# Order of waits, splits and sigmoids in three mixers and one norm of a float32 two-block kernel

**Profiler page.** One profiled execution on the slowest core, in us unless ns is written; L12 is line 12 of the kernel. 1 busy time (PEld: TensorE's weight loads), 2 busy tenths in 40 slices (PEclk: granted clock), 3 DMA queues, 4 the chain that ended last, 5 costly groups with the idle time before them and its releaser, 6 DMA issues.

```text
span 2093.5 us, 28979 instructions
## 1 busy us (share of the span) xinstructions
PE 2059.9 (98%) x11649; PEld 1790.4 (86%) x11649; DVE 1432.5 (68%) x1822; ACT 1028.6 (49%) x1279; POOL 36.3 (2%) x78
## 2 busy tenths in 40 slices
PE   7999999999999999999999999999999999999998
PEld 7788888999888888888899998888788799998887
DVE  5887788668777677767866786455654669656454
ACT  4443544444554363445444445444644668646443
POOL 0000000000000000000000000000000010000000
PEclk9999999999999999999999999999999999999999
DMA  9787698447678748868865496654755454456652
GB/s 316 258 283 251 193 290 253 128 139 253 230 256 267 245 168 277 264 202 260 287 183 145 143 300 192 203 188 141 234 188 183 135 160 137 161 183 210 192 190 80
DMA packets 355929, 438.04 MB, mean 209 GB/s; under 512 B 9571, under 2 KB 323371, under 8 KB 355796
## 3 DMA queue, kind: packets, MB, share of 16 engines
q1 hardware_dynamic: 350592, 420.51, 61.7%
q0 software_dynamic: 4160, 14.23, 3.1%
q10 hardware_dynamic: 1044, 1.46, 0.2%
HBM read 435.05 MB, written 1.11 MB: 208 GB/s over the span
## 4 chain that ended last, share of the span: by engine, by line
PE 88%; DVE 5%; ACT 4%; issue 1%; DMA 1%; DVEq 1%; SPq 0%; ACTq 0%
PE PC L1808 7%; PE PC L1810 7%; PE PC L1809 7%; PE PA L1808 6%; PE PA L1810 6%; PE PA L1809 6%; PE PB L1808 6%; PE PB L1810 6%; PE PB L1809 6%; PE PA L1801 4%; PE PA L1802 4%; PE PA L1803 4%; PE PC L1839 3%; PE PC L1976 2%; PE PC L1801 2%; PE PC L1803 2%
## 5 line engine op out<-in xcount | busy, mean ns | idle before, releaser
L1172 DVE TENSOR_TENSOR lo<-raw,hi 128x2048 fp32r<-128x2048 f32 x274 | 626.7, 2289 | 209.5 <-ACT hi L696 208.4
L696 ACT ACTIVATE hi<-raw 128x2048 fp32r<-128x2048 f32 x277 | 529.3, 1912 | 260.1 <-PE PC L1810 114.8
L1198 DVE SCALAR_TENSOR_TENSOR acc<-raw,cs,acc 128x256 f32<-128x256 f32 x448 | 217.2, 485 | 34.4 <-issue 0.9
L1808 PE MATMUL PA<-hi,nn 128*128 128x512 f32 (+1 forms) x528 | 210.3, 398 | 7.0 <-DVE nn L1274 5.9
L1801 PE MATMUL PA<-nn,hi 128*128 128x256 f32 x720 | 209.0, 290 | 0.4 <-ACT f L1089 0.4
L1810 PE MATMUL PA<-hi,nn 128*128 128x512 f32 (+1 forms) x528 | 206.0, 390 | 0.0
L1809 PE MATMUL PA<-lo,nn 128*128 128x512 f32 (+1 forms) x528 | 205.5, 389 | 0.0
L1802 PE MATMUL PA<-nn,lo 128*128 128x256 f32 x720 | 203.6, 283 | 0.0
L1803 PE MATMUL PA<-nn,hi 128*128 128x256 f32 x720 | 203.6, 283 | 0.0
L1808 PE MATMUL PB<-hi,nn 128*128 128x512 f32 x400 | 158.2, 395 | 0.5 <-DVE nn L1274 0.5
L1810 PE MATMUL PB<-hi,nn 128*128 128x512 f32 x400 | 156.6, 391 | 0.0
(11 more groups left out here) (317 smaller groups left out, 4088.8 us busy)
## 6 DMA issues: line engine op xcount, KB each, us to landing
raw<-in_w_in SPq DMA_DIRECT2D x90, 1024.0 KB, 5.4
raw<-in_ada_w SPq DMA_DIRECT2D x66, 1024.0 KB, 7.4
raw<-in_ffn_w_gate SPq DMA_DIRECT2D x88, 512.0 KB, 4.1
raw<-in_ffn_w_up SPq DMA_DIRECT2D x88, 512.0 KB, 5.2
raw<-in_ffn_w_down SPq DMA_DIRECT2D x44, 1024.0 KB, 5.2
raw<-in_ffn_w SPq DMA_DIRECT2D x88, 512.0 KB, 4.8
raw<-in_ffn_w SPq DMA_DIRECT2D x22, 1024.0 KB, 4.8
raw<-in_w_o SPq DMA_DIRECT2D x12, 1024.0 KB, 6.6
```

Of the source, the lines that this page charges most:

```text
L696: A(parts_of(n)[0], raw[:, n % 3, :], ACT.Copy).then_inc(hi_done, 1)
L1172: V.tensor_tensor(l, raw[:, n % 3, :], h.bitcast(F32), ALU.subtract).then_inc(lo_done, 1)
L1198: i = V.scalar_tensor_tensor(o, w[:, k, :], cs[:, k:k + 1], o, ALU.mult, ALU.add)
L1808: MM(o, xl, wh[:, c0:c0 + w], start=first, stop=False, skip_group_check=True)
```

**Old kernel.**

| | before |
|---|---|
| median of 3 runs | 2094.27 us (2092.14 to 2094.92) |
| profiled execution, own time | 2095.6 us |
| profiled execution, span | 2093.5 us |
| granted TensorE clock | 0.997 of full speed |
| TensorE busy | 2059.9 us (98%) |
| VectorE busy | 1432.5 us (68%) |
| ScalarE busy | 1028.6 us (49%) |

**Computes.**

```python
# first block, each of two layers
x = x + 0.5 * mod[:, 0, 2] * _swiglu(h, w_gate0, w_up0, w_down0)
x = x + mod[:, 1, 2] * _mixer(h, ...)
x = x + 0.5 * mod[:, 2, 2] * _swiglu(h, w_gate1, w_up1, w_down1)
return _rmsnorm(x, final_g)
# mixer of the second block
q, k, v, xr, xg = jnp.split(u @ w_in[l], splits, axis=-1)
xr = causal_conv(xr, conv_w[l], conv_b[l])
hr = rg_lru(xr, rg_a_w[l], rg_a_b[l], rg_x_w[l], rg_x_b[l], lru_lambda[l])
y_a = (hr * jax.nn.gelu(xg)) @ w_lru_out[l]
y_b = swa_sink_attention(q, k, v, attn_sinks[l], bias) @ w_attn_out[l]
g = jax.nn.sigmoid(u @ w_gate[l] + b_gate[l]).reshape(b, s, N_BRANCHES, d)
merged = g[:, :, 0] * y_a + g[:, :, 1] * y_b
h = h + rms_norm(merged @ w_o[l], mix_post_g[l])
```

**Change tried.** Five orders of work are changed; no arithmetic is.

- Block-1 mixers, TensorE: the first logits wait for 11 of the 12 query and key sums instead of all 12; the third logits (u = 1) wait for the twelfth.
- Last mixer, ScalarE: in the units that carry a gate, the split of a later unit comes ahead of the gate's sigmoids, and in the last of them the recurrence's square root comes between the two.
- Last mixer, TensorE: the tail's first unit also waits for the eighteenth pair of sigmoids.
- Last mixer, VectorE: the low part of the recurrence's last chunk comes ahead of a split.
- Change to the second block's first feed-forward, VectorE: the split of the feed-forward's first unit comes ahead of the final norm of the first 128 tokens.

```diff
@@ -1137,7 +1137,7 @@
                     recurrent_gates(j)
                 if i == 3 and 1 <= j < 4:
                     lru(j - 1, 2)
-                if i == 0 and j >= 1:
+                if i == 0 and 1 <= j < 4:
                     lru(j - 1, 1)
                 if i == 4 and 0 <= j < 4:
                     lru(j, 0)
@@ -1145,9 +1145,11 @@
                     after(b + 3 + u)
                     if SPREAD[u] == "q":
                         queries(u // 3 + 1, prod[(u + 1) % 2])
-                    elif SPREAD[u] in ("ga", "gc"):
+                    split(b + 6 + u)
+                    if i == 0 and j == 4:
+                        lru(j - 1, 1)
+                    if SPREAD[u] in ("ga", "gc"):
                         gate2(f1 if SPREAD[u] == "ga" else f2, SPREAD[u], 0, prod[1])
-                    split(b + 6 + u)
                 if i == 1 and j == 4:
                     lru(j - 1, 2)
 
@@ -1337,8 +1339,8 @@
                 elif s == 5:
                     add_gated(s, 0)
                     midway()
+                    split(BASE[s + 1])
                     final_norm(0)
-                    split(BASE[s + 1])
                     lows(Aq, 0, (0,))
                     add_gated(s, 1, (0,))
                     lows(Aq, 0, (1,))
@@ -1778,8 +1780,8 @@
                     chunk_T(8 + c, c, oH2, oL2)
 
             def last_chunks():
+                lru(3, 3)
                 split(b + 19)
-                lru(3, 3)
 
             tail(7, TAIL_AT2 + 3, TAIL2[3:], BANK2[3:], gate_home2, mH2, mL2, m322, ya2, False, 8, 19, last_chunks,
                  None)
@@ -2138,8 +2140,8 @@
                         half(c + u, prod[u], 0, nh, nl)
                         if u == 0 and j:
                             chunk_T(l * 4 + j - 1 if j > 1 else None, (j - 1) % 2, st0 + 4 * j)
-                        if j == 0 and u == 0:
-                            pe.wait_ge(qk_done, 12 * (l + 1))
+                        if j == 0 and u < 2:
+                            pe.wait_ge(qk_done, 12 * l + 11 + u)
                         tick(1, st0, 4 * j, 2 * u, v1, l * 4 + j if j else None)
                         half(c + u, prod[u], 1, nh, nl).then_inc(unit_done, 1)
                         tick(1, st0, 4 * j, 2 * u + 1, v1)
@@ -2222,6 +2224,7 @@
 
             def first_unit(k, o):
                 pe.wait_ge(ol_done, 16)
+                pe.wait_ge(sg_done, 18)
                 unit(k, o, oH2, oL2)
 
             def first_recurrent(k, o):
```

**Outcome.** Run time stayed within half a per cent, up by 0.18%.

The changed kernel takes 2097.34 us (median of 22 runs, 2095.99 to 2100.36) against 2093.53 for the kernel before beside it: 3.8 us more, a ratio of 1.0018 with a 95% interval of 1.0011 to 1.0024.

A forecast was written before the change was run, and what follows sets the result against it. The prediction took TensorE, busy for 98% of the span, as the bound, so only its waits count. Its terms, -1.4 + 0.5 + 1.0 + 2.4 = +2.5 us (0.12%), gave 2096.8 us, between 2093.5 and 2099.5.

The forecast's parts named there:

- Block-1 mixers: Block-1 mixers: first logits start at once, next logits still need VectorE's maximum; 0.7 us kept per mixer, -1.4 in all.
- Final norm behind a split: Change to the seventh feed-forward: the 2.29 us split precedes the final norm, so x comes about 0.5 us late: +0.5.
- First sigmoids behind a split: Last mixer: ScalarE's 1.9 us split delays the sigmoids the twelfth unit's bank needs; 0.9 returns from the oL wait: +1.0.
- Second sigmoids behind a split and the square root: Last mixer: first attention output unit must wait 5.0 us for these sigmoids, covering later waits of 2.6: +2.4 us.
- The sum for the end of the sigmoids: Last mixer, second sigmoid pair: 1803.7 + 1.9 + 1.0, about 1806.6, or 5.0 after TensorE is there.
- The delay was to cover both: Last mixer: the 5.0 us delay covers later waits of 1.43 for low parts and 1.2 for cL, 2.6 off.
- only TensorE's waits can move the end: Whole kernel: TensorE is busy for 98% of the span, so only its waits can move the end.

**Why the prediction was nearly right, and where its steps were off.**

The forecast was 2096.8 us, 2.5 more than before; measured were 2097.34, 3.8 more. The time came out closer than the difference by luck: the forecast started from 2094.27, the median of three runs, and the kernel before took 2093.53 beside the changed one.

The main cause of the measured 3.8 us is TensorE's new wait ahead of the tail's first unit in the last mixer. ScalarE now does a 1.9 us split, the recurrence's square root and the second sigmoids in that order, and TensorE asks for these sigmoids one unit before the unit whose bank they read. In the order before, no such wait was needed: the split for that unit came behind the sigmoids, so that TensorE's wait for its low part implied them. TensorE now stands for 4.9 us and then works at half clock for a time, which costs 1.9 us more. With ScalarE's old order put back and the new wait taken out, and the rest of the change left in, the kernel took 2091.34 us, 2.7 less than before; with the change whole it took 2097.34, 3.8 more.

- *Block-1 mixers, forecast -1.4 us.* Right. The wait of 1.1 us for the last key sum turned, in each of the two mixers, into one of 0.5 us at the next logits, because VectorE still has that sum and a split ahead of the first maximum: 1.2 us won.
- *Final norm behind a split, forecast +0.5 us.* Wrong; it was nothing. The forecast compared the end of the whole norm with the start of the transposes. The norm comes in two halves, and the first four of eight transposes need only the first, so the second half could end 0.3 us after they began (1460.59 against 1460.28) with no wait.
- *First sigmoids behind a split, forecast +1.0 us.* Right. TensorE's wait for the bank grew from 0.45 to 2.25 us, and the later wait of 0.9 us for oL (a low part of the attention's output) went: +0.9.
- *Second sigmoids behind a split and the square root, forecast +2.4 us.* That this wait is the largest term was right, and so was its size, 5.0 us forecast and 4.90 found; three parts of the step were off.
  - The sum for the end of the sigmoids added 1.0 us beside the 1.9 of the split. If that was for the square root, it priced work that stood ahead of these sigmoids before too. The 5.0 came out all the same, as 1.0 was taken off again for TensorE's own delay: the sigmoids ended 3.2 us after the unit's start in before (1803.79 and 1800.62), and 3.2 + 1.9 = 5.1.
  - Behind the wait, those of 1.43 us for a low part of the weights and 1.23 us for the low part of the recurrence (cL) went, so +2.2. The delay was to cover both, but the second goes without it: in the run without the new wait it was absent too, as VectorE now makes that low part ahead of a split. The forecast had no term for VectorE's order.
  - The clock was left out; the forecast held that only TensorE's waits can move the end. While TensorE stood, its granted clock fell, and it was 0.50 for the first 4.3 us of the work that followed. With the wait filled by 38 products that nobody uses, the clock stayed at 1.00 and the same unit took 5.82 us instead of 7.74: +1.9 that the forecast did not have.

The sum of the measured terms is -1.2 + 0 + 0.9 + 2.2 + 1.9 = +3.8 us. The forecast of +2.5 was low by 1.3: it had 0.5 too much for the norm and 1.9 too little for the clock. The terms are from single profiled executions, which differ by 3.4 us where the clock losses elsewhere are left out, so that the sum meets the medians to 0.1 us is partly chance.

Behind the wait three products took 0.64 us (213 ns each) at the low clock; with the wait filled they took 0.36 us (120 ns each) at the full one. The Trainium skill, page "TensorE: Matmul & The Clock Gate", section "Wait — 56ns, not 53.3ns?", puts back-to-back products N columns wide N / 1.2 GHz apart at the low clock, and N / 2.4 GHz and 2.5 ns at the full one; for 256 columns that is an estimate of 213 and 109 ns. The trace agrees at the low clock and shows a little more at the full one.

In ScalarE's chain behind the split a table load took 1.28 us, and the square root began 1.29 us after its load had begun (1799.69 and 1798.40). The Trainium skill, page "ScalarE: Activation LUTs", section "What ACT_TABLE_LOAD costs", counts 1.28 us for the load and 1.38 us for a drain at each switch. The load agrees; the drain isn't seen in this stretch, and the measurement decides.

That the place of the wait matters, and not only the order, was shown by moving it one unit on, to the unit whose bank the sigmoids read: TensorE then waited 2.02 us instead of 4.90, at full clock, and the kernel took 2094.35 us, level with before (the ratio's interval is 0.09% to either side). Without 2.9 us of waiting and 1.9 us of half clock the changed kernel's 2097.34 would be about 2092.5, and the two of eleven executions with a mean granted clock of 0.999 took 2092.28 and 2093.0; the others had a lower clock and took longer. Where it fell in them is open.

**What to carry to other kernels.**

When an engine's order is turned round, ask for every consumer of what now comes later, and for whether a wait that used to be implied by another has to be written out; put it at the first instruction that needs it, not one unit ahead. For an idle stretch of TensorE, add to the wait what the clock takes away after it: read the granted clock of the stretch behind, not only the wait. Where the clock falls in one execution and not in the next, as it did here in a stretch that the change doesn't touch, compare stretches and several executions, not two spans. And where an input arrives in parts, set each part against the instruction that uses it, not the whole against the first use.

**What the runs showed of the hardware that was not expected.**

A single wait of 4.90 us, in a kernel whose TensorE is otherwise busy for 98% of the span, was followed by 4.3 us at a granted clock of 0.50 (1.2 of 2.4 GHz), and cost 1.92 us beyond itself. Behind the wait of 2.02 us in the kernel with the wait moved, the clock read 1.00. Yet in the same trace another wait, of 2.01 us and for the normed tokens ahead of the last mixer, was followed by a low clock:

```profile
1650.40:1656.20 5.80, 4.90 (x25) 3.67 (x23) 4.02 (x10) 4.31 (x16) 0.00 (x0) 1.00 0.52 176
1656.20:1658.20 2.00, 0.00 (x0) 0.03 (x1) 1.93 (x6) 2.00 (x7) 0.00 (x0) 1.00 0.00 0
1658.20:1662.20 4.00, 4.00 (x21) 4.00 (x22) 1.75 (x5) 3.83 (x12) 0.57 (x1) 0.57 0.35 131
```

So the length of a wait alone doesn't tell. In the 5.8 us ahead of this one TensorE was busy for 4.90 us, ahead of the other for all 5.80. And from 57.5 to 61.2 us the clock was 0.56 in the profiled execution of before and 1.00 in that of the changed kernel, at the same products and with TensorE busy throughout.
